# Order of state products and numerators inside an mLSTM chunk (third phase of a hybrid decoder layer)

**Trace summary.** How to read it: one execution, slowest core, us unless ns; L and a number is a source line. 1 busy time by engine, 2 the same in 40 slices (tenths; PEclk the granted TensorE clock), 3 DMA queues, 4 the chain that set the end, 5 groups by cost and what they waited for, 6 DMA issues and landing times.

```text
span 2233.5 us, 29615 instructions; the slowest of 8 cores (2199.5 to 2233.5 us)
## 1 busy us (share of the span) xinstructions
PE 1785.6 (80%) x9887; PEld 940.3 (42%) x9887; DVE 1298.5 (58%) x3087; ACT 1017.1 (46%) x2156; POOL 946.4 (42%) x991
## 2 busy tenths in 40 slices
PE   3788398679489999999999557977787778787875
PEld 3643173334245555555555233433343334343332
DVE  0166447666267567667667355565757565747554
ACT  0222112231268778887777355543444444444421
POOL 1055336666321121123223044655564647474733
PEclk9999679889799999999999766979787879888888
DMA  9746423663864554655444522728282838382733
GB/s 187 188 150 202 125 87 98 172 163 96 165 161 145 161 150 152 167 150 154 144 130 130 192 81 90 253 82 269 76 279 80 254 105 251 108 260 100 236 104 122
DMA packets 265320, 347.29 MB, mean 155 GB/s; under 512 B 71504, under 2 KB 225232, under 8 KB 254928
## 3 DMA queue, kind: packets, MB, share of 16 engines
q1 hardware_dynamic: 159376, 240.66, 33.7%
q10 hardware_dynamic: 85504, 84.29, 12.2%
q0 software_dynamic: 20288, 20.45, 6.6%
HBM read 258.43 MB, written 108.40 MB: 164 GB/s over the span
## 4 chain that ended last, share of the span: by engine, by line
PE 40%; DVE 8%; ACT 7%; DMA 7%; POOL 4%; issue 4%; ACTq 2%; SPq 2%; POOLq 0%; DVEq 0%
PE ps L65 38%; DMA o_d<-orow 3%; DMA y<-xr 2%; ACTq L110 2%; SPq L110 2%; PE ps L68 2%; DVE Cst L89 1%; POOL yminT L83 1%; DVE xr L83 1%; ACT hn L71 1%; ACT vt L71 1%; ACT e L71 1%; DVE e L89 1%; DVE bn L101 1%; ACT Pb L71 1%
## 5 line engine op out<-in xcount | busy, mean ns | idle before, releaser
L65 PE MATMUL ps<-hB,W 128*128 128x512 bf16 x1536 | 367.8, 383 | 1.5 <-DVE ob L89 1.5
L83 POOL TENSOR_TENSOR qr<-rt,rt 128x512 bf16<-128x512 f32 x128 | 245.2, 1952 | 244.1 <-DVE rt L83 244.1
L65 PE MATMUL ps<-hT,WA 128*128 128x512 bf16 x1024 | 247.7, 401 | 32.3 <-DVE rt L83 23.0
L71 ACT ACTIVATE Pb<-sm,orow 128x256 bf16<-128x256 f32 (+1 forms) x384 | 181.5, 473 | 90.6 <-DVE orow L92 90.3
L65 PEld LDWEIGHTS ps<-hB,W 128*128 128x128 bf16 x1536 | 141.9, 99 | 147.7 <-issue 11.7
L86 POOL TENSOR_SCALAR ob<-tnh 128x512 bf16<-128x512 f32 x128 | 100.2, 783 | 219.5 <-ACT tnh L71 208.0
L65 PE MATMUL ps<-W,hB 128*128 128x512 bf16 x768 | 182.0, 380 | 0.0
L65 PEld LDWEIGHTS ps<-hT,WA 128*128 128x128 bf16 x1024 | 103.9, 103 | 162.9 <-issue 26.0
L83 POOL TENSOR_TENSOR rs<-mv,cols 128x4 f32<-128x4 f32 x48 | 10.8, 224 | 363.5 <-DVE mv L104 351.3
L89 DVE SCALAR_TENSOR_TENSOR cacc<-xm,convw,cacc 128x512 f32<-128x512 bf16 x192 | 159.8, 832 | 6.8
L92 DVE CUSTOM_DVE_ANT_0 sm<-ps,masks 128x256 f32<-128x256 f32 (+1 forms) x384 | 128.2, 390 | 57.1 <-PE ps L65 34.3
(11 more groups left out here) (174 smaller groups left out, 3589.2 us busy)
## 6 DMA issues: line engine op xcount, KB each, us to landing
wr<-wbf_d SPq DMA_DIRECT2D x56, 1024.0 KB, 7.6
xt<-x SPq DMA_DIRECT2D x32, 512.0 KB, 7.0
xr<-x ACTq DMA_DIRECT2D x32, 512.0 KB, 6.6
y<-xr SPq DMA_DIRECT2D x32, 512.0 KB, 8.1
o_d<-orow SPq DMA_DIRECT2D x96, 132.0 KB, 3.2
orr<-o_d ACTq DMA_DIRECT2D x24, 528.0 KB, 11.3
stg<-w_ada SPq DMA_DIRECT2D x6, 2048.0 KB, 26.7
q_d<-qr SPq DMA_DIRECT2D x96, 128.0 KB, 1.7
```

Source lines behind the costliest of these rows:

```text
L65: return self.real.matmul(*a, **k) if self.real is not None else Nothing()
L71: return self.real.activation(*a, **k) if self.real is not None else Nothing()
L83: return self.real.tensor_tensor(*a) if self.real is not None else Nothing()
```

**Old kernel.**

| | before |
|---|---|
| median of 3 runs | 2229.0 us (2224.62 to 2243.03) |
| the profiled execution | 2235.29 us, span of its slowest core 2233.5 us |
| spans of the eight cores | 2199.5 to 2233.5 us |
| granted TensorE clock, core means | 0.886 to 0.899 |
| busy share of the span | PE 80%, DVE 58%, ACT 46%, POOL 42% |
| in the stretch 1610 to 1730 us (of 120 us) | PE 93.47, DVE 75.85, ACT 49.15, POOL 71.01 us busy, clock 0.84 |

**Reference program.**

```python
def step(carry, inp):                       # over the chunks
    c_st, n_st, m_st = carry
    c_l, n_l, a_c, bl, q_c = inp
    num_inter = jnp.einsum('bhde,bhte->bhtd', c_st, q_c)     # state BEFORE the chunk
    den_inter = jnp.einsum('bhe,bhte->bht', n_st, q_c)
    m_new = jnp.maximum(bl + m_st, a_c)
    c_st = decay[..., None, None] * c_st + gain[..., None, None] * c_l
    n_st = decay[..., None] * n_st + gain[..., None] * n_l
    ...
smat = jnp.einsum('bhcte,bhcse->bhcts', q, k) * jnp.exp(dmat - m_t[..., None])
num = w_inter[..., None] * num_inter + jnp.einsum('bhcts,bhcsd->bhctd', smat, v)
den = w_inter * den_inter + jnp.sum(smat, axis=-1)
h = num / jnp.maximum(jnp.abs(den), jnp.exp(-m_t))[..., None]
```

**Patch.** In every chunk the list of places gets another order. Before: cb0, S, cb1, st0, cb2, st1, cb3, st2, st3, num0, num1. After: cb0, cb1, S, cb2, cb3, num0, st0, num1, st1, st2, st3. The number of places is the same, so the projections' matmul groups keep their distances in the list, but stand between other places. The loads and the merges that are tied to a place move with it: `merge` and `wf` stand ahead of `st2`.

```diff
         if it < NBLK:
             c = 4 * a + t
-            chunk = [("in", a, t)] + ([("q", a, i) for i in range(8)] if t == 0 else []) + [("cb", a, t, 0), ("S", a, t), ("cb", a, t, 1), ("st", a, t, 0), ("cb", a, t, 2), ("st", a, t, 1),
-                     ("cb", a, t, 3), ("st", a, t, 2), ("st", a, t, 3), ("num", a, t, 0), ("num", a, t, 1)]
+            chunk = [("in", a, t)] + ([("q", a, i) for i in range(8)] if t == 0 else []) + [("cb", a, t, 0), ("cb", a, t, 1), ("S", a, t), ("cb", a, t, 2), ("cb", a, t, 3), ("num", a, t, 0),
+                     ("st", a, t, 0), ("num", a, t, 1), ("st", a, t, 1), ("st", a, t, 2), ("st", a, t, 3)]
         places = []
```

**Outcome.** The kernel now needs 1.1% more time.

| | before | after |
|---|---|---|
| median | 2229.34 us (4 runs, 2224.62 to 2243.03) | 2256.82 us (4 runs, 2251.73 to 2265.59) |
| ratio | | 1.0114, 95% interval 1.0063 to 1.0165 |
| span of the slowest core, profiled execution | 2233.5 us | 2263.8 us |

The kernel became about 1.1% slower. The forecast was 2197 us with a range of 2165 to 2230 us. In some executions the cores of one die, or of both, have a lower granted clock and take longer; every ratio leaves these out, while the medians given with the experiments are of all executions.

A forecast was written before the change was run, and what follows sets the result against it. TensorE has least slack, its pauses set by in-order queues; at most 117 us of waits were reachable. Per block 3 + 1 + 2 - 2 = 4 us, over eight blocks 32 us: 2229 - 32 = 2197 us, range 2165 to 2230 us.

The forecast's parts named there:

- 4 us less for a block of four chunks: Third phase, per block: 3 + 1 + 2 - 2 = 4 us gained, 32 us over eight blocks.
- that multiply stays ... 1 us back: Third chunk: xr's long multiply on VectorE stays, numerators now queue behind it too; 1 us of the 6.12 us pause gained.
- more matmuls in front: Third chunk: more matmuls stand ahead of the numerators queued behind xr's multiply; part of the 1 us gain.
- the tanh now stands ahead of that load ... 2 us: Fourth chunk, 4.12 us pause: ScalarE's tanh moves ahead of the xr load, a numerator further back; 2 us gained.
- the wait of the second numerator goes, 3 us: First and second chunk: the second numerator's wait goes, about 1.5 us each, 3 us gained.
- the strongest one for a slower kernel: Last three state products wait for VectorE updates queued behind two numerators; 1.3 us more a chunk adds 42 us, 2239 us.
- the 2 us that I had set down as lost to the multiplies in the second chunk: Second chunk: two xr multiplies fall between the Cst updates that the last state products wait for; 2 us lost.
- The VectorE wait for a late Cb copy: VectorE's Cst updates stop waiting for a late Cb copy; in the fourth chunk one had waited 5.93 us.

**Why the prediction was wrong.**

Forecast were 2197 us, 1.4% faster; measured were 2256.82 us, 1.1% slower (ratio 1.0114, interval 1.0063 to 1.0165). I had expected 4 us less for a block of four chunks, and a block of the traces grew by 4.6 us, from 113.1 to 117.7 us.

The main cause is not the order of numerators and state products but the score tile `S`, which the change moved one place later, behind the second state copy; in the third chunk this puts it behind VectorE's first long multiply. With `S` put back alone, and all four copies still in front and the numerators still between the state products, the steady blocks returned to 113.3 us and the kernel to a ratio of 1.0041; and moving `S` later by that one place in the kernel before, with the loads tied to it and nothing else, lengthened its blocks to 117.1 us and the kernel to a ratio of 1.0077. The undoing and the doing agree, 4.4 and 4.0 us a block. Of the 27.6 us by which the third phase grew in the traces (940.5 to 968.1 us), 20.5 went with `S` put back, and moving only `S` and its loads later in the kernel before brought 26.0. The loads are not what does it in the third chunk: with only the loads of `S` put back it stayed at 25.9 us.

How it costs: in the third chunk VectorE has two long multiplies of xr, rows of an earlier block that are being normalised (128x1024, both operands in SBUF), and GpSimd adds to xr what VectorE has multiplied. With `S` late, its mask comes to stand between the two multiplies, and the second is issued later. By then GpSimd has taken up the addition that the first multiply released, and the second multiply waits until it is over: it took 3.17 us on average after the change and 1.70 us before, 3.40 us in the single case that is shown, where GpSimd's addition of 2.35 us had begun 0.03 us earlier, while the shortest of them took 1.2 us. Of 2560 such multiplies in ten traces, all 1816 that took over 1.35 us ended 1.08 us after the GpSimd instruction that was running when they were issued. The Trainium skill states such a rule, page "SBUF — State Buffer", section "Who interferes with whom": a VectorE instruction with two SBUF inputs contends with a GpSimd instruction that reads SBUF, and the order of issue decides which of them has to wait. The trace agrees: 2.35 us of addition and about 1.1 us of multiply make the 3.40 us. TensorE then waits 2.8 us for the mask and 2.8 us for the gated numerators hg in each third chunk, where it waited 3.6 us for the state Cst before. The mask comes late because the first multiply stands in front of it, and VectorE idles for that one too, 3.28 us in the case shown, until ScalarE has xr ready. But within the changed kernel the six third chunks whose second multiply took 2.2 us or less took 23.4 us, and the other 42 took 26.6; so the long second multiply is what counts. TensorE's granted clock was 0.915 in these chunks, 0.925 before, and 1.00 with `S` put back.

Step by step:

- Third chunk, "that multiply stays ... 1 us back". This is the step that failed. I took the multiply's duration as a fixed cost to queue behind, from one row of 3.05 us that was among the four longest of 48, and did not ask what made it long: GpSimd's addition to xr. The change itself made the long case the rule. Nor had the sum any term for the score tile, whose mask the change put behind the first multiply. The chunk grew by 2.4 us instead of losing 1. With `S` put back alone it is 22.3 us, 1.4 us shorter than before the change, but not for the reason that I had given, more matmuls in front: TensorE's waits in it fell only from 3.7 to 3.4 us, while its busy time fell from 19.8 to 18.7 us at the higher clock.
- Fourth chunk, "the tanh now stands ahead of that load ... 2 us". The wait for the tanh outputs tg did go, 4.55 us a block to none. But it came back at the next places that ScalarE holds: 2.30 us for a state copy that stands behind the same load, and 4.54 us for the tanh of a later matmul group (gm7), because the change moved the load of the attention rows, tied to the first numerator, in front of it. I had followed one load of ScalarE's queue and not the other. Chunks 4 and 1 together took 59.6 us after 58.2. With the attention load alone put back behind that tanh, the ratio was 1.0067 and the block 114.8 us; on top of the score tile's return it gave nothing more (113.6 against 113.3 us), for with `S` back TensorE waits only 0.2 us for this tanh and 5.2 us for the state copy in front of it. It is not free elsewhere: moved forward alone in the kernel before, the attention load gave a ratio of 1.0059 (1.0022 to 1.0096).
- First and second chunk, "the wait of the second numerator goes, 3 us". It went, from 2.06 and 1.72 us to nothing. But the state products, now close together at the end of the chunk, wait for their Cst updates instead: 4.68 us in the first chunk (2.18 before) and 3.76 us in the second (none before). This is the mechanism that I had named as the strongest one for a slower kernel. It took back 6.3 us a block where the numerators' waits gave 3.8, in two of the four chunks; in the other two the state products hardly waited. Other waits shrank, so that the two chunks together took 64.1 us after 64.4. With the 2 us that I had set down as lost to the multiplies in the second chunk, that chunk's balance was close: +0.5 us forecast, +0.8 measured.
- The VectorE wait for a late Cb copy went, as said: idle time before the Cst updates fell from 81.4 to 8.3 us (whole kernel, from the profile of its slowest core). The blocks did not get shorter by it.

What stays open: 6.5 of the 27.6 us by which the third phase grew lie in the first two blocks, and they stay with `S` put back (148.8 us before, 155.3 after, 155.5 with `S` back). With the attention load alone moved forward in the kernel before they took 154.6 us, for a wait of 6.0 us for the tanh at the end of the second block; in the changed kernel that wait is 1.1 us there, so its growth has another make-up, which was not followed. With `S` and the attention load both put back the ratio is 1.0025 (0.9995 to 1.0054), so whether the order of numerators and state products has a small price or none can't be told.

**What to carry to other kernels.**

An instruction's duration in a trace can hold a wait for another engine. Before a duration is put into a sum, look at all its instances: levels that stand apart (1.2, 1.6, 2.2 and 3.4 us here) can tell of a collision. Compare the end of a long one with the end of what the other engine was doing: here the difference was 1.08 us every time. A change may turn the rare level into the common one. And when places of a common list are moved, follow everything that is tied to them, on each in-order engine, up to the next instruction that someone waits for; here the score tile, which moved by one place along the way, cost more than what the change was about.

**What the runs showed of the hardware that was not expected.**

The collision goes both ways. In one third chunk of the changed kernel VectorE's second multiply took 1.22 us, and GpSimd's two additions beside it took 5.76 us together; with `S` put back two such additions, with no multiply beside them, took 4.66 us:

```profile
1756.43 1.22 DVE L83 TENSOR_TENSOR xr<-xr,lng_bc 128x1024 f32<-128x1024 f32 x1
...
1756.41 5.76 POOL L83 TENSOR_TENSOR xr<-xr,lnb_bc 128x1024 f32<-128x1024 f32 x2
```

There the GpSimd record begins before that of the multiply and yet it was GpSimd that waited, while with the same 0.02 us between the starts it was VectorE that waited in the kernel with only the loads of `S` put back (1754.87 and 1754.89, a multiply of 3.40 us). So records that start 0.02 us apart do not tell by themselves who was first.

Issuing a load is not free for the engine that issues it. The attention rows' four loads held ScalarE's queue for 5.4 us a block before the change, 8.2 us after it, and 13.3 us in the kernel before with a late `S` (means over the traces), with the same bytes. What sets this time was not followed.
